# Attention in a hybrid decoder trunk: the samples' softmax and turns placed ahead of the last two prompt heads

## What was changed

- The samples' window softmax is started in the first round of the pair loop, that of the selected branch right after the third pair's scaling. Both come ahead of the bias, maxima, exponentials and scaling of prompt heads 6 and 7.
- The 12 turns use banks 6, 7, 2 and 3 instead of 0, 1, 4, 5, 6 and 7 (banks 0, 1, 4 and 5 hold the scores of heads 6 and 7 meanwhile). The bias of heads 6 and 7 is read out of them between the copies of the turns.
- The turns of heads 6 and 7 go behind value batch 1, their weighing behind batch 2, and the statistics of the attention norm move from behind batch 1 to behind batch 3.
- ScalarE's share of the page loads of batch 5 is issued ahead of the attention norm's squares; the load of the second output weight moves from batch 2 to batch 4.

```diff
@@ sync
                 for b in range(NB):
                     values(sp, b, "full", slice(0 if b else 4, None))
-                    if b == 2:
+                    sp.wait_ge(S["kring_free"], 22)
+                    sp.wait_ge(S["vring_free"], b * 5 + 5)
+                    sp.dma_start(VW[b % 2], row("win_v", lay * NB + b)).then_inc(S[f"vwin{b % 2}_full"], 16)
+                    if b == 4:
                         sp.wait_ge(S["po_done"], NQ)
                         sp.wait_ge(used[1], J_OUT // 2)
                         sp.dma_start(slot(1), row("w_out", lay * 8 + 1)).then_inc(full[1], 16)
-                    sp.wait_ge(S["kring_free"], 22)
-                    sp.wait_ge(S["vring_free"], b * 5 + 5)
-                    sp.dma_start(VW[b % 2], row("win_v", lay * NB + b)).then_inc(S[f"vwin{b % 2}_full"], 16)
@@ turn_pieces
-                src = bank([0, 1, 4, 5, 6, 7][i % 6])
+                src = bank(TURN_BANKS[i % 4])
...
+            TURN_BANKS = [6, 7, 2, 3]
@@ tensor
                     turn_and_weigh(i, ((i + 1, 1),))
-                turn_p(6, a)
-                turn_p(7, b_)
...
                 for i, n in enumerate(TURNS):
-                    if i >= 6:
-                        pe.wait_ge(S["st_copied" if i % 2 else "st_evac"], i // 2 - 2)
+                    if i >= 4:
+                        pe.wait_ge(S["st_copied" if i % 2 else "st_evac"], i // 2 - 1)
                     if i == 0:
+                        pe.wait_ge(S["pt_evac"], NQ - 1)
                         pe.wait_ge(S["sw_ready"], 2)
+                    if i == 2:
+                        pe.wait_ge(S["kgroup_evac"], 11)
                     if i == 3:
                         pe.wait_ge(S["sw_ready"], 3)
-                    if i == 4:
-                        pe.wait_ge(S["pt_evac"], NQ + 1)
-                    if i == 6:
-                        weigh(6, a, 1)
-                        weigh(7, b_, 1)
+                        pe.wait_ge(S["po_evac"], NQ)
...
                     if b == 1:
+                        turn_p(6, a)
+                        turn_p(7, b_)
+                    if b == 2:
+                        weigh(6, a, 1)
+                        weigh(7, b_, 1)
+                    if b == 3:
                         for c in range(SC):
                             pe.wait_ge(S["an_sq"], c + 1)
...
-                    if b == 3:
                         pe.drain().then_inc(S["o_done"], 1)
@@ scalar
                 for i in range(3):
                     for j, h in enumerate(HEADS):
                         turned(2 * i + j, h)
-                    for j, h in enumerate(HEADS):
-                        prompt_exp(2 * i + 2 + j, h)
-                act.wait_ge(S["sw_max"], 1)
-                sample_exp(1, SW)
+                    if i < 2:
+                        for j, h in enumerate(HEADS):
+                            prompt_exp(2 * i + 2 + j, h)
+                    if i == 0:
+                        act.wait_ge(S["sw_max"], 1)
+                        sample_exp(1, SW)
+                act.wait_ge(S["sw_max"], 2)
                 sample_exp(0, SS)
-                for j, h in enumerate(HEADS):
-                    turned(6 + j, h)
...
                 values(act, 3, "rest")
+                for j, h in enumerate(HEADS):
+                    prompt_exp(6 + j, h)
                 norm_squares(act, "sn", lambda c: HC[:, c, :], SC)
                 norm_root(act, "sn", 1, NV[:, 0, :], NR[:, 0, :])
                 act.wait_ge(S["sn_stat"], SC)
                 values(act, 4, "rest")
+                for j, h in enumerate(HEADS):
+                    turned(6 + j, h)
+                values(act, 5, "rest")
+                act.wait_ge(S["po_evac"], NQ + 2)
                 for c in range(SC):
...
-                for b in range(5, NB):
+                for b in range(6, NB):
@@ vector
+                dve.tensor_reduce(SM[:, 56:58], mxw, AXX, ALU.max)
+                dve.drain()
+                dve.tensor_scalar(SM[:, 56:58], SM[:, 56:58], -1.0, None, ALU.mult).then_inc(S["sw_max"], 1)
                 for i in range(3):
                     prompt_scale(2 * i, a)
                     prompt_scale(2 * i + 1, b_)
                     keys_out(i + 1, 0)
-                    prompt_bias(2 * i + 2, a)
-                    prompt_bias(2 * i + 3, b_)
-                    keys_out(i + 1, 1)
-                    masked(i)
-                    if i == 2:
-                        masked(3)
-                    prompt_out(2 * i)
+                    if i < 2:
+                        prompt_bias(2 * i + 2, a)
+                        prompt_bias(2 * i + 3, b_)
+                        keys_out(i + 1, 1)
+                        masked(i)
+                        prompt_out(2 * i)
+                masked(2)
+                keys_out(3, 1)
+                masked(3)
...
-                prompt_scale(6, a)
-                prompt_scale(7, b_)
+                prompt_out(4)
                 dve.wait_ge(S["gsum_done"], 1)
...
                     dve.drain().then_inc(S["st_copied"], 1)
-                    if i == 5:
-                        prompt_out(6)
+                    if i in (3, 7):
+                        j = i // 4
+                        prompt_scores(6 + j, HEADS[j])
+                for j, h in enumerate(HEADS):
+                    prompt_max(h)
+                for j, h in enumerate(HEADS):
+                    prompt_scale(6 + j, h)
                 norm_all(dve, "sn", lambda c: HC[:, c, :], lambda c: HC[:, c, :], C_NSSM, SC)
+                prompt_out(6)
```

More of the change, by code:

```diff
@@ L1076, in _ @@
                     turn_and_weigh(i, ((i + 1, 1),))
-                turn_p(6, a)
-                turn_p(7, b_)
-                banks_ = [0, 1, 4, 5, 6, 7]
                 pe.wait_ge(S["fresh_evac"], 1)
@@ L1085, in _ @@
                 for i, n in enumerate(TURNS):
-                    if i >= 6:
-                        pe.wait_ge(S["st_copied" if i % 2 else "st_evac"], i // 2 - 2)
+                    if i >= 4:
+                        pe.wait_ge(S["st_copied" if i % 2 else "st_evac"], i // 2 - 1)
                     if i == 0:
+                        pe.wait_ge(S["pt_evac"], NQ - 1)
                         pe.wait_ge(S["sw_ready"], 2)
+                    if i == 2:
+                        pe.wait_ge(S["kgroup_evac"], 11)
                     if i == 3:
                         pe.wait_ge(S["sw_ready"], 3)
-                    if i == 4:
-                        pe.wait_ge(S["pt_evac"], NQ + 1)
-                    if i == 6:
-                        weigh(6, a, 1)
-                        weigh(7, b_, 1)
+                        pe.wait_ge(S["po_evac"], NQ)
                     for m, (src, x, w) in enumerate(blocks[2 * n:2 * n + 2]):
                         for k in range(NKV):
-                            o = bank(banks_[i % 6])[0:w, 256 * m + 128 * k:256 * m + 128 * k + 128]
+                            o = bank(TURN_BANKS[i % 4])[0:w, 256 * m + 128 * k:256 * m + 128 * k + 128]
                             mm = pe.transpose(o, src[:, k, P * x:P * x + w], ident)
@@ L1875, in _, with prompt_scores @@
                 d1, dcp, slh = const(K_D1), const(K_DCP), const(K_SLH)
-                def prompt_bias(n, h):
+                def prompt_scores(n, h):
                     dve.wait_ge(S["ps_done"], n + 3)
@@ L1887, in prompt_bias, with prompt_max @@
                     dve.drain()
+                def prompt_max(h):
                     for c, v in enumerate((h.p1, h.p0, h.pc)):
@@ L1892, in prompt_bias @@
                     dve.tensor_scalar(h.m, h.m, -1e20, -1.0, ALU.max, ALU.mult).then_inc(S["ps_max"], 1)
+                def prompt_bias(n, h):
+                    prompt_scores(n, h)
+                    prompt_max(h)
                 def prompt_scale(n, h):
@@ L1932, in _ @@
                     keys_out(i + 1, 0)
-                    prompt_bias(2 * i + 2, a)
-                    prompt_bias(2 * i + 3, b_)
-                    keys_out(i + 1, 1)
-                    masked(i)
-                    if i == 2:
-                        masked(3)
-                    prompt_out(2 * i)
+                    if i < 2:
[7 more added lines that the diff above has]
+                masked(3)
                 dve.drain()
                 dve.tensor_reduce(SM[:, 54:56], mxs, AXX, ALU.max)
-                dve.tensor_reduce(SM[:, 56:58], mxw, AXX, ALU.max)
                 dve.drain()
-                dve.tensor_scalar(SM[:, 54:58], SM[:, 54:58], -1.0, None, ALU.mult).then_inc(S["sw_max"], 1)
-                prompt_scale(6, a)
-                prompt_scale(7, b_)
+                dve.tensor_scalar(SM[:, 54:56], SM[:, 54:56], -1.0, None, ALU.mult).then_inc(S["sw_max"], 1)
+                prompt_out(4)
                 dve.wait_ge(S["gsum_done"], 1)
```

## The program it belongs to

```python
def masked_softmax(s, valid):
    s = jnp.where(valid, s.astype(jnp.float32), -jnp.inf)
    m = jnp.max(s, axis=-1, keepdims=True)
    m = jnp.where(jnp.isfinite(m), m, 0.0)
    e = jnp.exp(s - m)
...
def mix_output(ssm_y, gates, o_cmp, o_slc, o_win, p):
    attn = gates[..., 0:1] * o_cmp + gates[..., 1:2] * o_slc + gates[..., 2:3] * o_win
    attn = attn.reshape(bsz, t_len, ATTN_WIDTH).astype(ssm_y.dtype)
    h = jnp.concatenate([rmsnorm(ssm_y, p['norm_ssm_out']), rmsnorm(attn, p['norm_attn_out'])], axis=-1)
    return h @ p['w_out']
```

## Where the time went without the edit

| | |
|---|---|
| time, median of 3 runs | 3321.86 us |
| profiled execution, its own time | 3324.57 us |
| span of its trace | 3322.8 us |
| TensorE (PE) busy | 3149.3 us, 95% |
| VectorE (DVE) busy | 1821.1 us, 55% |
| ScalarE (ACT) busy | 1203.7 us, 36% |
| mean DMA rate over the span | 174 GB/s |
| mean granted TensorE clock | 0.981 of full speed |

### Profiler output for the unedited kernel

One profiled execution on the slowest core, in us unless ns is written; L12 is line 12 of the kernel. 1 busy time (PEld: TensorE's weight loads), 2 busy tenths in 40 slices (PEclk: granted clock), 3 DMA queues, 4 the chain that ended last, 5 costly groups with the idle time before them and its releaser, 6 DMA issues. The chain is left out here.

```text
span 3322.8 us, 56751 instructions
## 1 busy us (share of the span) xinstructions
PE 3149.3 (95%) x22022; PEld 2832.6 (85%) x22022; DVE 1821.1 (55%) x2434; ACT 1203.7 (36%) x1485; POOL 352.9 (11%) x676
## 2 busy tenths in 40 slices
PE   7999998789999999999999999987899999999998
PEld 5776776579999999999967767765799999999998
DVE  6886565635444444444478855566354444444444
ACT  3112553424333333333331135534243333333333
POOL 3002243310000000000030022343100000000000
PEclk9999998999999999999999999989899999999999
DMA  6346366754444444444244364577544444444443
GB/s 229 146 163 242 102 213 220 253 197 171 156 173 156 172 157 170 159 155 174 102 174 171 140 234 135 196 233 247 197 152 169 160 168 160 166 162 153 176 152 129
DMA packets 142956, 579.77 MB, mean 174 GB/s; under 512 B 22113, under 2 KB 91618, under 8 KB 117058
## 3 DMA queue, kind: packets, MB, share of 16 engines
q1 hardware_dynamic: 107298, 472.78, 38.6%
q0 software_dynamic: 26688, 77.46, 6.8%
q10 hardware_dynamic: 8800, 27.40, 2.2%
HBM read 570.02 MB, written 24.18 MB: 179 GB/s over the span
## 5 line engine op out<-in xcount | busy, mean ns | idle before, releaser
L1180 PE MATMUL banks<-normed_hi,weights_hi 128*128 128x288 f32 x4224 | 1250.9, 296 | 6.5 <-DVE ffn_hidden L1561 3.4
L1180 PE MATMUL banks<-normed_lo,weights_hi 128*128 128x288 f32 x4224 | 1246.1, 295 | 0.0
L1180 PE MATMUL banks<-normed_hi,weights_lo 128*128 128x288 f32 x4224 | 1241.9, 294 | 0.0
L1561 DVE TENSOR_TENSOR weights_lo<-weight_slots,weights_hi 128x2048 fp32r<-128x2048 f32 x294 | 682.1, 2320 | 958.5 <-ACTq L1479 957.2
L1476 ACT ACTIVATE weights_hi<-weight_slots 128x2048 fp32r<-128x2048 f32 x292 | 559.1, 1915 | 1052.5 <-PE banks L1180 1050.6
L1180 PEld LDWEIGHTS banks<-normed_hi,weights_hi 128*128 128x128 f32 x4224 | 791.5, 187 | 8.6 <-issue 4.8
L1180 PEld LDWEIGHTS banks<-normed_hi,weights_lo 128*128 128x128 f32 x4224 | 795.7, 188 | 0.0
L1180 PEld LDWEIGHTS banks<-normed_lo,weights_hi 128*128 128x128 f32 x4224 | 793.1, 188 | 0.0
L760 PE MATMUL banks<-normed,weight_slots 128*128 128x288 f32 x1664 | 415.4, 408 | 0.0
L760 PEld LDWEIGHTS banks<-normed,weight_slots 128*128 128x128 f32 x1664 | 312.3, 190 | 97.2 <-issue 14.6
L959 PE MATMUL banks<-conv_high,conv_weights 128*128 128x508 f32 x1024 | 333.1, 407 | 14.8 <-DVE conv_low_b L1561 9.8
(11 more groups left out here) (338 smaller groups left out, 2928.9 us busy)
## 6 DMA issues: line engine op xcount, KB each, us to landing
weight_slots<-in_w_gu SPq DMA_DIRECT2D x88, 2048.0 KB, 7.4
weight_slots<-in_w_down SPq DMA_DIRECT2D x44, 2048.0 KB, 7.4
weight_slots<-in_w_in SPq DMA_DIRECT2D x26, 2048.0 KB, 8.8
arena<-in_cache_cmp SPq DMA_DIRECT2D x256, 128.0 KB, 4.2
arena<-in_cache_cmp POOLq DMA_DIRECT2D x256, 128.0 KB, 4.2
weight_slots<-in_w_out SPq DMA_DIRECT2D x16, 2048.0 KB, 7.6
out_win_kept<-in_win_rows ACTq DMA_DIRECT2D x32, 508.0 KB, 7.4
weight_slots<-in_w_glu SPq DMA_DIRECT2D x8, 1024.0 KB, 6.3
```

What stands on the lines that cost most here:

```text
L1180: mm = pe.matmul(out, wt[:, buf, col], x[:, rhs + c, :], start=begin and c == 0 and i == 0, stop=(hf == 1 if end is None else end) and c = ...
L1561: return dve.tensor_tensor(out, a, b, op)
```

## Measured

About level: a run takes 0.22% more time than it did.

| | before | after |
|---|---|---|
| median of 20 runs | 3321.94 us | 3330.84 us |
| lowest to highest | 3317.61 to 3330.24 | 3324.82 to 3340.89 |
| ratio, 95% interval | | 1.0022 [1.0016, 1.0028] |
| span of the profiled execution | 3322.8 us | 3327.9 us |

What follows compares the result with a forecast made beforehand. The prediction took TensorE as the engine the whole program waits for, idle while VectorE works ahead of the value batches. Gains less costs, 10 - 6 - 5 + 6, gave 5 to 6 us a layer, 11 in both: 3311 us, range 3302 to 3320.

Steps and rivals of the forecast that it cites:

- The value stage begins 10 us earlier: Start of value batch 0: with bias, maxima and scaling of heads 6 and 7 moved, near 631, 10 us earlier.
- The turns and the weighing of the last two heads cost 6 us inside the value stage: TensorE in the value stage: moved work of heads 6 and 7 takes an estimated 6 us, with little idle time there.
- New waits of some 5 us, for ScalarE's exponentials ahead of the first norm's sums and for its copy of a head's turn: Value stage: the 2.10 us wait at the first norm grows 2 to 3 us; second head's turn waits about 2.
- Batch 5 wins 4 us, the attention norm's statistics 2: Value stage: earlier page loads win some 4 us at batch 5; statistics overlapping batch 3 win some 2 us.
- Nothing else in the stage waits: Value stage behind batch 5: unstated assumption; the sum holds no term for waits at later batches.
- 10 - 6 - 5 + 6: Per-layer sum: earlier start, less moved work, less new waits, plus batch 5 and statistics; given as 5 to 6 us.
- The strongest case for a loss that the prediction named: Value stage: new waits each over 4 us, slower clock, batch 5 later behind moved load; 6 us a layer lost; chance 0.06.

## Review

### Why the prediction was wrong

The main cause lies in the value stage, where TensorE goes through eight batches, one per sample, each of which needs pages of cached values. After the change, a 128 KB page that batch 6 needs is issued in the same moment as the 2 MB load of the first output weight, and lands only with it, 14.2 us later; with that load out of its way it took 9.6 us. TensorE waits 5.31 us for it, then runs 80 matmuls and half an output projection more slowly, part of them at the lower clock (4.49 us instead of 2.39, 4.82 instead of 4.15): 8.1 us in the first layer. The second layer shows the same: 14.3 us for the page, a wait of 5.35 us, and 7.9 us in all. With that load alone put behind the last pages, the wait fell to 0.66 us and the changed kernel took 3317.72 us, 0.9973 [0.9964, 0.9983] of the kernel before, instead of 3330.84 us; the same move left the kernel before where it was (3323.80 against 3325.13 us).

Point by point, in the first layer:

- *The value stage begins 10 us earlier*: right. It began at 631.86 instead of 641.06; counted from the last key products, which were 1.47 us late in this execution before the changed stretch, 10.7 us earlier.
- *The turns and the weighing of the last two heads cost 6 us inside the value stage*: right, 2.1 and 4.3 us.
- *New waits of some 5 us, for ScalarE's exponentials ahead of the first norm's sums and for its copy of a head's turn*: the size came out, partly by luck. The second head's turn waited 1.97 us, as said. The wait ahead of the first norm's sums grew only from 2.10 to 3.15 us, by half of what was forecast; but batch 0 and those sums ran longer, 4.24 for 3.09 us and 6.39 for 5.09, at a granted clock of 0.71 and 0.73 where it had been 1.00. The sum had put nothing for the clock. Together 5.5 us.
- *Batch 5 wins 4 us, the attention norm's statistics 2*: right, 5.2 and 1.85 us.
- *Nothing else in the stage waits*: this step failed. The sum stopped at batch 5 and put nothing, without a reason, for the batches behind it; batch 6 cost 8.1 us. It did not ask what else moves when the attention norm goes from behind batch 1 to behind batch 3. ScalarE issues its pages of batch 6 behind that norm's squares and root, and so no longer at 666 to 670 us but at 669.5 to 672. The load of the first output weight, which SP issues as soon as its window values are out, moved the other way, from 676.25 to 671.62. Two transfers that had been 6 us apart fell on one moment.

The forecast had added up 10 - 6 - 5 + 6, which is 5, and called it 5 to 6 us a layer. The measured terms of the first layer add up: 6.3 (moved work), 2.0 and 1.1 (waits), 2.5 (lower clock early on), 8.1 (batch 6), less 1.9 and 5.2, make 12.9 us, and the stage grew by 12.86. Against 10.7 won ahead of it, the first layer loses 2.2 us there, the second 0.9 by the same count (88.22 to 89.08 us from the last key products to the end of the batches). The profiled pair differs by 5.1 us; the remaining 2 us lie outside the changed stretch, and these traces don't put them down to the change. The medians differ by more, 8.9 us; what fills that gap is not shown.

The strongest case for a loss that the prediction named was near but on the wrong transfer: batch 5 late behind the load of the second output weight, which the change moves to batch 4. With that load alone moved, in the kernel before, the time rose to 3342.33 us and batch 5 waited 9.89 us instead of 4.22, so the danger was real; but the change also lets ScalarE issue its pages of batch 5 at 655 us, ahead of that load. With the load put back at batch 2 (and the last two heads' buffers elsewhere) the changed kernel kept its time, 3330.84 us, and its wait ahead of batch 6, 4.99 us.

Without the collision the forecast holds in the first layer only. With the load of the first output weight last, that layer takes 82.2 us from the last key products to the end of the batches, against 87.0 before, 4.8 us less where 5 to 6 were forecast. The second takes 86.84 against 88.22, only 1.4 us less, and the whole is 7.4 us faster where 11 were forecast. The term of the new waits was too small there. The first norm's sums in that layer:

```profile
2286.88 7.10 PE L668 MATMUL banks<-squares_var,consts 128*128 128x288 f32 x16 [6.09 <-ACT squares_var L663]
```

Before, they waited 1.67 us and ran 5.09. With the wait for the turn (2.57 us) and batch 2, which ran 1.7 us longer than in the first layer (granted clock 0.61), that makes 10.7 us where 5 were put.

How the load holds the page up can be read from the packets that each queue moved. Queue q10 is ScalarE's (from 600 to 700 us it moved 3.28 MB, which are the 25 pages that ScalarE issued then), q0 is POOL's, and q1 moves SP's transfers. Packets, MB and share of 16 engines, in the kernel after, 678 to 683 us:

```profile
q1 hardware_dynamic: 188, 1.98, 94.3%
q10 hardware_dynamic: 181, 0.16, 9.6%
```

and with the load of the first output weight last, 678 to 682 us:

```profile
q1 hardware_dynamic: 744, 0.77, 56.1%
q10 hardware_dynamic: 746, 0.68, 50.6%
```

In both the two queues move nearly the same number of packets, but not of bytes. While the load goes by, SP's packets have 10.5 KB and ScalarE's 0.9 KB, and ScalarE's queue gets 0.03 MB in a microsecond; without it both have about 1 KB, and ScalarE's gets 0.17. The Trainium skill, DMA: Bandwidth & Descriptors, section "Queues, rings and completion order", says that each DMA engine goes round the queues it has work for, packet by packet. The equal counts, 188 to 181 and 744 to 746, agree with that.

The pages that POOL issued beside the load landed in 5.6 us, and its queue moved no packet from 678 to 683 us: they were through before the load's large packets came. In the run with the second output weight's load put back, POOL's pages of that moment did share the time with them, and took 7.8 and 10.2 us, ScalarE's 12.7. With ScalarE's five pages of batch 6 issued by POOL, in nearly the same 3 us, the kernel took 3320.69 us.

What makes up the other 9.6 us of the page is open. From 669 to 672.9 us ScalarE's queue moved no packet at all, though its first page was issued at 669.49, with the load last nearly the same; no run shows why.

### What to carry to other kernels

When a change moves an engine's waits, list every transfer that engine issues behind them, and every large transfer that another queue issues at about the new time; a sum over the one batch that waited before is not enough. Keep large loads that are not urgent behind the small pages that the next stage waits for, and see that this order comes from the program and not from where two engines happen to stand. How long a small transfer takes beside a large one is read from both queues' packets, not from its own size. A stage whose first wait has been removed shows the next one, so read the issue times of the whole stage.

### What the runs showed of the hardware that was not expected

A 128 KB page's time to landing depended on what moved beside it: the same last page of batch 6, issued at nearly the same time by ScalarE, took 14.2 us with a 2 MB load of SP beside it and 9.6 with that load moved behind. Two queues that both had work moved packets one for one (188 and 181 in 5 us), so that the queue with packets of 0.9 KB beside some of 10.5 KB got 0.16 of 2.14 MB.

TensorE's granted clock halved after the waits. Windows of the kernel after (stretch, its length, granted clock, DMA share, GB/s):

```profile
680.00:685.00 5.00, 0.98 0.99 390
685.00:690.00 5.00, 0.50 0.92 308
690.00:695.00 5.00, 0.84 0.01 6
```

The clock is near full speed (2.4 GHz) in the stretch that holds most of the wait of 5.31 us, at half (1.2 GHz) when the matmuls come back at 685.80, and rises again in the next stretch.

Identical work also came out differently from run to run with the clock. The same 96 matmuls of the output projection, behind waits of the same kind (1.9 to 3.0 us), took 13.23 us before (714.69 to 727.92) and 14.75 after (718.34 to 733.09), with granted clocks of 1.00 and 0.88; but the kernel before with only the first output weight's load moved, which was no slower as a whole, took 14.75 us for them in the first layer and 15.86 in the second. Differences of 1 to 3 us there say nothing of a change.
